# Sums of squared queries and keys by two rounded matrix products in place of one fp32 product

## The chip, the cores and the metric

The kernel runs on one core of one Trainium2 chip. The metric is the device time of one launch in microseconds (us). Three runs of the kernel before took 2116.46, 2117.44 and 2120.59 us; their median, 2117.44 us, is the time before.

## The reference

One step of a decoder trunk: an RMS norm, one input projection, three token mixers in parallel (HGRN2, gated DeltaNet, mLSTM), a gated merge, an output projection and a feed-forward block, for 1024 prompt tokens and 8 sequences of 4 sample tokens, with 1024 model columns and 4 heads of 128. What the change touches is the front of the gated DeltaNet mixer: a causal convolution of width 4 over the 12 column tiles of key, query and value (128 columns each), a SiLU, and for the eight tiles of key and query a division by the length of each head's row:

```python
def l2n(x):
    return x * lax.rsqrt(jnp.sum(x * x, -1, keepdims=True) + EPS)

conv = sum(buf[:, j:j + t_len] * cw[j] for j in range(CONV_W))
conv = jax.nn.silu(conv)
cq, ck, cv = jnp.split(conv, 3, axis=-1)
o_gd, S1_gd = gdn_scan(l2n(heads(cq)) * HEAD_DIM ** -0.5, l2n(heads(ck)), heads(cv), beta, logg, S0_gd)
```

The delta rule that follows solves, for each chunk of tokens, a unit triangular system made of the products of the normed keys.

## The kernel before, in words

All activations are held transposed: 128 columns of the model on the partitions, the T = 1056 tokens (1024 + 32) along the free dimension, in three groups of GN = 352. Each engine runs one written-out program in order; the engines meet only through counting semaphores, and a wait holds up all that stands behind it on its engine. Nothing reorders work at run time.

**Dense tiles.** The input projection is a sequence of column tiles. `dense` (L435 to L454) computes a tile on TensorE: for each of three token groups, 8 k-steps of three products (high x high, high x low, low x high of operands cut into a rounded part and a remainder), 72 products of 352 columns, all at L451. The groups go alternately to two PSUM banks, which ScalarE (ACT) empties (`evac_proj`, `evac_conv`: L526, L529, L530, later L470). The weights of the next tile are rounded by ACT (`make_hi`, L425) and their remainder is taken by GpSimd (POOL, `make_lo`, L431).

**The convolution stage.** `conv_program` runs over the dense tiles t = 4 to 16 and pairs each with conv tile c = t - 4, whose projection was dense tile c + 2. Its steps for one c, all in `conv_post`:
- VectorE (DVE): four taps (L562, L565 three times) and a clamp (L567), started a tile early, for c + 1 ("conv"); then the product with the sigmoid (L581, L582, "cs"); then the norm of the tile before (L606, "qn").
- ACT: three activations that make the sigmoid (L570 to L574); after the first bank of the dense tile is emptied, logarithm and exponential of the sums (L601, L603, "rs", for c - 1) and the squares of this tile (L588, "sq"); then the other two banks.
- TensorE: after the 72 products of the dense tile, the sums of squares ("nq", L594): three products of a matrix of ones with the squares, so that the sum over the partitions lands on every partition. Both operands are fp32, and the profile shows two matrix instructions for each product.
- SyncE (SP) stores the finished tile (L609) and loads weights.

Only the tiles c = 0 to 7 (`NORMED`) have squares, sums and norms. For c = 1 DVE and ACT also prepare decay factors between conv tiles (`inverse_decay`, L682 to L692), and for c = 1 to 4 TensorE multiplies the normed keys of head c - 1 with themselves ahead of its sums (`inverse_blocks`, L705), which waits for the norm of that head and for DVE's use of the head before; DVE takes the results in its turn of c + 1 (L713, eight small products). SP writes the finished blocks out and reads them back (L728, L731, `ld` and `b_a`), and POOL then solves the triangular blocks in 31 dependent steps (`inverse_steps`, L754 and L757) between its weight remainders, from tile c = 6 on. DVE transposes the result (L762, `inverse_turned`), SP stores it, and the gated DeltaNet mixer starts from it; its first chunk loads `d_t`, `d_tt`, `d_z`, `d_bc` on SP in that order, and ACT empties dense banks (L470) behind exponentials of `d_de` (L1608).

The stretch of conv tile c on TensorE is thus: dense tile, blocks (c = 1 to 4 only), sums. On DVE, in the order of `conv_program`: conv of c + 1, cs of c, qn of c - 1, decay (c = 1), blocks (c = 2 to 5). Buffers: `u_q` holds the squares of one tile; `u_qh`, new with the change, lies in the arena under the buffers of the row stage, which `rows_done` waits for; `u_ql`, new as well, is the place of `u_q` itself, so that the remainder is written over the squares.

Of the kernel before, what the change touches and what calls it, by code (L numbers as in the profile page):

```python
# [126 lines left out]
def build(nc, xT, w_proj, w_half, w_full, w_dn, par, con, rowpar, segrow, m0, conv0, st_ml, st_mn, st_gd, st_hg,  # L127
# [8 lines left out]
    with ExitStack() as ctx:  # L136
        def sb(name, shape, dt=F32):
            return ctx.enter_context(nc.sbuf_tensor(name, shape, dt))
# [7 lines left out]
        stage = sb("stage", [P, 2, T])  # L146
        prm = sb("prm", [P, PC_ALL])
        cst0 = sb("cst0", [P, CC_NEGP])
        ident, ones = cst0[:, CC_ID:CC_ID + P], cst0[:, CC_ONE:CC_ONE + P]


# [84 lines left out]
        with ExitStack() as a:  # L236
# [5 lines left out]
            u_q = arena(a, "u_q", [P, T])  # L242
            u_r = arena(a, "u_r", [P, T])
        with ExitStack() as a:
            arena(a, "xn_gap3", [P, 2 * KT * T])
            g_x = arena(a, "g_x", [P, 3 * N4])
            g_sg = arena(a, "g_sg", [P, 3 * N4])
            g_sl = arena(a, "g_sl", [P, 3 * N4])
            g_k = arena(a, "g_k", [P, N4])
            g_lf = arena(a, "g_lf", [P, N4])  # L250
            g_b = arena(a, "g_b", [P, N4])
            g_m = arena(a, "g_m", [P, N4])
            g_e2 = arena(a, "g_e2", [P, 2, N4])
            g_in = arena(a, "g_in", [P, 3 * N4])
            g_v = arena(a, "g_v", [P, N4])
            g_dq = arena(a, "g_dq", [P, 7 * 256])
            g_kl = arena(a, "g_kl", [P, 7 * N4])
            g_dk = arena(a, "g_dk", [P, 7 * 256])
            g_ql = arena(a, "g_ql", [P, 7 * 256])
            g_vt = arena(a, "g_vt", [P, N4])  # L260
            g_S = arena(a, "g_S", [P, N4])
            g_Ss = arena(a, "g_Ss", [P, DEC_BATCH, H, HD])
            gx_h = arena(a, "gx_h", [P, 4 * H * NS])
            g_lg = arena(a, "g_lg", [P, 6 * N4])
            g_rl = arena(a, "g_rl", [P, CH])

            g_vx = g_kl
            g_oc = g_lg[0:NS, 2 * N4:3 * N4]
            g_qm = g_lg[:, 3 * N4:3 * N4 + DEC_BATCH * (H * NS + DEC_SEQ)]
            g_bks = [g_x[:, 0:N4], g_dq[:, N4:2 * N4]]  # L270
            g_rrs = [g_rl, g_m[:, N4 // 2:N4 // 2 + CH]]


            g_long = [[g_lg[:, m * N4:(m + 1) * N4] for m in range(6)],
                      [g_x[:, 0:N4], g_sg[:, N4 // 4:N4], g_k, g_lf, g_b, g_x[:, N4:2 * N4]]]
# [43 lines left out]
        with ExitStack() as a:  # L319
            arena(a, "xn_gap5", [P, 2 * KT * T])  # L320
            arena(a, "b_gap", [P, 2 * CONV_LEN])
            b_t = arena(a, "b_t", [P, 32, 32])
            arena(a, "b_gap0", [P, 10624 - 2 * CONV_LEN - 1024])
            b_l = arena(a, "b_l", [P, NCH, H, 32])
            b_e = arena(a, "b_e", [P, NCH, H, 32])
            b_u = arena(a, "b_u", [P, 256])
            arena(a, "b_gap1", [P, 17800 - 12672 - 256])
            b_tt = arena(a, "b_tt", [P, 32, 32])
            b_a = arena(a, "b_a", [P, 32, 32])
        with ExitStack() as a:  # L330
            arena(a, "xn_gap6", [P, 2 * KT * T])
            arena(a, "t_gap", [P, 27648 - 2 * N4 - 32])
            d_t0 = arena(a, "d_t0", [P, N4])
            d_tt0 = arena(a, "d_tt0", [P, N4])
        with ExitStack() as a:
# [150 lines left out]
        def conv_names(c):  # L486
            return f"a{c} b{c} c{c} d{c} x{c}"

        def silu_names(c):
            return f"s{c} t{c}"  # L490

        cv_dve = steps("cv_dve", " ".join([conv_names(0)] + [(conv_names(c + 1) + " " if c + 1 < NCONV else "") + silu_names(c) + (f" n{c - 1}" if 0 < c <= NORMED else "")
                                                             for c in range(NCONV)]))
        cv_act = steps("cv_act", " ".join(f"e{c} l{c} s{c}" + (f" u{c - 1} v{c - 1} w{c - 1} r{c - 1}" if 0 < c <= NORMED else "") + (f" q{c}" if c < NORMED else "")
                                          for c in range(NCONV)))
        cv_pool = steps("cv_pool", "z " + " ".join(f"h{c}" for c in range(NBUF)) + " p0 s0 " + " ".join(
            (f"h{c + NBUF} " if c + NBUF < NCONV else "") + f"p{c + 1} s{c + 1}" for c in range(NCONV - 1)))
# [48 lines left out]
        def conv_post(kind, eng, op, c):  # L546
# [37 lines left out]
            if op == "sq":  # L584
                eng.wait_ge(*cv_dve.after(f"t{c}"))
                if c:
                    eng.wait_ge(*cv_pe.after(f"n{c - 1}"))
                eng.activation(u_q[:, :], o, ACT.Square).then_inc(*cv_act.step(f"q{c}"))  # L588
            if op == "nq":
                eng.wait_ge(*cv_act.after(f"q{c}"))  # L590
                if c:
                    eng.wait_ge(*cv_act.after(f"w{c - 1}"))
                for g in range(TG):
                    i = eng.matmul(M[3 + g][:, 0:GN], ones, u_q[:, cols(g)], start=True, stop=True)  # L594
                i.then_inc(*cv_pe.step(f"n{c}"))
            if op == "rs":
                eng.wait_ge(*cv_pe.after(f"n{c}"))
# [13 lines left out]
        def conv_program(kind, eng):  # L611
# [5 lines left out]
            if kind == "dve":  # L617
                post("conv", 0)
                for c in range(NCONV):
                    if c + 1 < NCONV:  # L620
                        post("conv", c + 1)
                    post("cs", c)
                    if 0 < c <= NORMED:
                        post("qn", c - 1)
                    if c == 1:
                        inverse_decay(kind, eng)
                    if 2 <= c < 2 + H:
                        inverse_blocks(kind, eng, c - 2)
                inverse_turned(kind, eng)
            if kind == "pool":  # L630
                conv_tails(eng, 0)
# [3080 lines left out]
        @block.vector  # L3712
        def _(dve):

            dve.wait_ge(const_ld, 32)
            logits = prm[:, PC_LB:PC_LB + H]
            dve.tensor_tensor(lbt[:, 0, :], logits, logits, ALU.subtract).then_inc(*lb_dve.step("d"))
            dve.wait_ge(*lb_act.after("e"))
            dve.reciprocal(lbt[:, 2, :], lbt[:, 1, :]).then_inc(*lb_dve.step("r"))
            dve.wait_ge(*lb_dve.after("r"))  # L3720
            dve.tensor_tensor(lbt[:, 3, :], lbt[:, 1, :], lbt[:, 2, :], ALU.mult).then_inc(*lb_dve.step("n"))
            dve.wait_ge(*lb_dve.after("n"))
            dve.tensor_tensor(lbt[:, 4, :], lbt[:, 3, :], lbt[:, 3, :], ALU.subtract).then_inc(*lb_dve.step("lb"))
            dve.wait_ge(*lb_dve.after("lb"))
            dve.tensor_scalar(lbt[:, 5, :], lbt[:, 4, :], -1.0, 1.0, ALU.mult, ALU.add).then_inc(*lb_dve.step("om"))
            dve.wait_ge(*lb_dve.after("om"))
            dve.wait_ge(*lb_act.after("ln"))
            for k in range(KT):
                first_sum("dve", dve, k)
            norm_scale("dve", dve, "1", xin, nrs[:, :], (nsq[:, :], ntmp[:, :]), PC_N1)  # L3730
            mix_program("dve", dve)
            merge_all("dve", dve)
            for d in range(KT):
                out_proj("dve", dve, d)
            feed_forward("dve", dve)
# [110 lines left out]
```

## Time and profile before

| | |
|---|---|
| median of three runs | 2117.44 us (2116.46 to 2120.59) |
| the profiled execution's own time | 2115.05 us |
| its span in the profile | 2113.2 us |
| TensorE busy | 2072.4 us, 98% of the span |
| VectorE / ScalarE / GpSimd busy | 1187.0 / 889.6 / 940.9 us |
| convolution stage (dense tiles 4 to 16) | about 71.5 to 225 us from the span's start |

Times in the views are counted from the start of the span. The profile models the end of a matrix instruction, so neighbouring ones overlap in it; the distance from start to start is what they cost the engine. A timeline row gives the start, the duration, engine, line, operation, tiles and shapes, the number merged (x4), and in brackets the idle time ahead of it and what ended that. In the chain of waits a row is a start, a length and an operation: the chain is followed back from the last instruction to what released each step.

### The profile page before, as it was taken

What the parts mean: (1) busy time and instruction counts of PE and PEld (TensorE: products, weight loads), DVE (VectorE), ACT (ScalarE), POOL (GpSimd) and SP (SyncE); (2) the same over time, 40 slices, a digit from 0 to 9 for tenths busy, and PEclk for the clock granted to TensorE, in tenths of its full rate; (3) what the DMA queues carried; (4) which work ended last, traced back from release to release, by engine and by line L of the source; (5) the groups of instructions that cost most, each with busy time, mean ns of one, the idle gap of its engine ahead of it and who ended that gap; (6) DMA issues with size and microseconds to landing.
All of it is one profiled execution on the core that took longest, in us unless ns stands there. A gap on an engine that the chain in (4) does not pass through costs nothing.

```text
span 2113.2 us, 39502 instructions
## 1 busy us (share of the span) xinstructions
PE 2072.4 (98%) x14742; PEld 1998.3 (95%) x14742; DVE 1187.0 (56%) x1883; ACT 889.6 (42%) x1696; POOL 940.9 (45%) x736
## 2 busy tenths in 40 slices
PE   7999999999999999999999999999999999999997
PEld 6999999999899999899999899999999999999996
DVE  5788433343765655234445456577545458766665
ACT  5555333333355655133333233335444445444434
POOL 2338722222311211321213222228867777988886
PEclk9999999999999999999999999999999999999999
DMA  4214546352335242265643454324444447544422
GB/s 176 74 63 131 167 141 199 117 152 69 102 121 156 85 129 71 92 211 146 192 132 100 159 179 143 128 86 140 150 148 139 158 169 257 168 134 147 135 89 88
DMA packets 229927, 287.68 MB, mean 136 GB/s; under 512 B 42190, under 2 KB 163570, under 8 KB 229670
## 3 DMA queue, kind: packets, MB, share of 16 engines
q1 hardware_dynamic: 202700, 244.70, 37.2%
q10 hardware_dynamic: 27098, 41.23, 5.3%
q8 instruction: 84, 1.38, 0.3%
q14 instruction: 45, 0.37, 0.1%
HBM read 194.66 MB, written 91.21 MB: 135 GB/s over the span
## 4 chain that ended last, share of the span: by engine, by line
PE 76%; POOL 7%; issue 6%; DVE 4%; DMA 4%; ACT 2%; SPq 2%; ACTq 0%; DVEq 0%; POOLq 0%
PE D L451 38%; PE PB L3022 26%; POOL w_lo L431 1%; POOL b_t L757 1%; PE MM L1325 1%; POOL b_u L754 1%; DVE u_x L565 1%; DMA w_raw<-in_w_half 1%; DMA d_bc<-rowd 1%; POOL lw_lo L2960 1%; POOL ring_lo L2960 0%; DMA g_in<-proj 0%; PE MM L1924 0%; POOL w_lo L2960 0%; DMA acc<-resid 0%
## 5 line engine op out<-in xcount | busy, mean ns | idle before, releaser
L451 PE MATMUL D<-xn_hi,w_hi 128*128 128x352 f32 x1992 | 664.0, 333 | 5.9 <-ACT stage L470 4.4
L451 PE MATMUL D<-xn_lo,w_hi 128*128 128x352 f32 x1992 | 643.4, 323 | 0.0
L451 PE MATMUL D<-xn_hi,w_lo 128*128 128x352 f32 x1992 | 643.1, 323 | 0.0
L431 POOL TENSOR_TENSOR w_lo<-w_raw,w_hi 128x1024 fp32r<-128x1024 f32 (+1 forms) x105 | 244.5, 2328 | 827.0 <-ACT w_hi L425 827.0
L451 PEld LDWEIGHTS D<-xn_hi,w_hi 128*128 128x128 f32 x1992 | 374.8, 188 | 24.3 <-issue 16.4
L451 PEld LDWEIGHTS D<-xn_lo,w_hi 128*128 128x128 f32 x1992 | 375.0, 188 | 4.7 <-issue 3.8
L451 PEld LDWEIGHTS D<-xn_hi,w_lo 128*128 128x128 f32 x1992 | 374.9, 188 | 0.0
L3022 PE MATMUL PB<-x_hi,w_hi 128*128 128x264 f32 x876 | 250.3, 286 | 5.9 <-ACT stage L3058 2.8
L3022 PE MATMUL PB<-x_hi,w_lo 128*128 128x264 f32 x876 | 249.9, 285 | 0.0
L3022 PE MATMUL PB<-x_lo,w_hi 128*128 128x264 f32 x876 | 249.8, 285 | 0.0
L3022 PE MATMUL PB<-x_lo,ring_hi 128*128 128x264 f32 x860 | 244.6, 284 | 0.0
L3022 PE MATMUL PB<-x_hi,ring_lo 128*128 128x264 f32 x860 | 244.5, 284 | 0.0
L3022 PE MATMUL PB<-x_hi,ring_hi 128*128 128x264 f32 x860 | 244.3, 284 | 0.0
L3191 DVE TENSOR_TENSOR acc<-acc,PB 128x264 f32<-128x264 f32 x336 | 139.5, 426 | 109.3 <-PE PB L3022 103.5
L470 ACT ACTIVATE stage<-D 128x352 f32<-128x352 f32 x177 | 80.6, 459 | 233.5 <-PE D L451 214.6
L3022 PEld LDWEIGHTS PB<-x_hi,w_hi 128*128 128x128 f32 x876 | 165.7, 189 | 6.9 <-issue 5.4
L425 ACT ACTIVATE w_hi<-w_raw 128x1024 fp32r<-128x1024 f32 (+1 forms) x105 | 100.6, 958 | 161.0 <-PE D L451 117.8
L3022 PEld LDWEIGHTS PB<-x_hi,w_lo 128*128 128x128 f32 x876 | 165.6, 189 | 0.0
L3022 PEld LDWEIGHTS PB<-x_lo,w_hi 128*128 128x128 f32 x876 | 165.6, 189 | 0.0
L3022 PEld LDWEIGHTS PB<-x_hi,ring_hi 128*128 128x128 f32 x860 | 162.0, 188 | 0.1
L3022 PEld LDWEIGHTS PB<-x_hi,ring_lo 128*128 128x128 f32 x860 | 161.9, 188 | 0.0
L3022 PEld LDWEIGHTS PB<-x_lo,ring_hi 128*128 128x128 f32 x860 | 161.8, 188 | 0.0
(594 smaller groups left out, 3719.8 us busy)
## 6 DMA issues: line engine op xcount, KB each, us to landing
w_raw<-in_w_proj SPq DMA_DIRECT2D x73, 512.0 KB, 3.7
proj<-stage ACTq DMA_DIRECT2D x60, 528.0 KB, 2.7
hd<-stage SPq DMA_DIRECT2D x64, 264.0 KB, 2.5
f_rs<-hd SPq DMA_DIRECT2D x50, 264.0 KB, 2.8
stage<-hd SPq DMA_DIRECT2D x48, 264.0 KB, 2.8
w_raw<-in_w_full SPq DMA_DIRECT2D x24, 512.0 KB, 4.5
stage<-proj SPq DMA_DIRECT2D x23, 528.0 KB, 3.5
hd<-f_rs SPq DMA_DIRECT2D x32, 264.0 KB, 2.1
```

Of the source, the lines that this page charges most:

```text
L425: nc.scalar.activation(w_hi[t.slot][:, 0:kt, :], buf[:, 0:kt * P].rearrange("p (k m) -> p k m", m=P), ACT.Copy).then_inc(w_hi_made, 1)
L431: nc.gpsimd.tensor_tensor(w_lo[t.slot][:, 0:kt, :], raw(t)[0][:, 0:kt * P].rearrange("p (k m) -> p k m", m=P), w_hi[t.slot][:, 0:kt, :].bi ...
L451: last = nc.tensor.matmul(D[b][:, 0:GN], w[t.slot][:, k, :], x, start=(k == 0 and n == 0), stop=(k == kt - 1 and n == 2))
L470: nc.scalar.activation(stage[:, t.slot, g * GN:(g + 1) * GN], D[t.bank(g)][:, 0:GN], ACT.Copy).then_inc(bank_free[t.bank(g)], 1)
L565: eng.scalar_tensor_tensor(x, conv_in(c)[:, j + 1:j + 1 + CONV_LEN], tap(j + 1), x, ALU.mult, ALU.add).then_inc(*cv_dve.step(f"{now}{c}"))
L754: pool.tensor_tensor(part, b_a[:, k + 1:BLK, k:k + 1].to_broadcast([P, n, k + 1]), b_t[:, k, 0:k + 1].unsqueeze(1).to_broadcast([P, n, k + ...
L757: pool.tensor_tensor(b_t[:, k + 1:BLK, 0:k + 1], b_t[:, k + 1:BLK, 0:k + 1], part, ALU.subtract).then_inc(*iv_pool.step(f"t{k}"))
L1325: i = eng.matmul(level(j, keys)[:, at:at + hf], hn(g_kl, j * N4)[:, h, keys], g_ql[:, j * HF + at:j * HF + at + hf], start=True, stop=True)
L2960: pool.tensor_tensor(w_slot(s, i, True), w_from(s, i), w_slot(s, i, False).bitcast(F32), ALU.subtract).then_inc(fw_pool, 1)
L3022: made = pe.matmul(to, w[:, k, :], x, start=fresh and k == 0 and j == 0, stop=k == len(ks) - 1 and j == 2, skip_group_check=True)
L3191: dve.tensor_tensor(to, to, bank8(bank_of(s, i, n)), ALU.add).then_inc(f_dve, 1)
```

## The change

The squares are made twice by ACT: once in fp32 into `u_q` and once more into `u_qh`, whose type is rounded fp32 (F32R). DVE subtracts the second from the first ("lq") and writes the remainder, also F32R, over `u_q`. TensorE multiplies the ones, now an F32R copy made once by DVE at its start, with the rounded part and then with the remainder, adding both into the same bank: six F32R products for each tile in place of three fp32 ones. On DVE the new step stands at the end of its turn of c, behind qn of c - 1, the decay and the blocks; TensorE's sums wait for it instead of for ACT's squares. ACT's first squares wait for `rows_done`. Two zeroed tiles, `d_t0` and `d_tt0`, lie 96 elements lower in the arena.

```diff
+        ones_r = sb("ones_r", [P, P], F32R)
...
+            u_ql = arena(a, "u_ql", [P, T], F32R)
...
+            u_qh = arena(a, "u_qh", [P, T], F32R)
...
                 if c:
                     eng.wait_ge(*cv_pe.after(f"n{c - 1}"))
+                else:
+                    rows_done(eng)
                 eng.activation(u_q[:, :], o, ACT.Square).then_inc(*cv_act.step(f"q{c}"))
+                eng.activation(u_qh[:, :], o, ACT.Square).then_inc(*cv_act.step(f"h{c}"))
+            if op == "lq":
+                eng.wait_ge(*cv_act.after(f"h{c}"))
+                eng.tensor_tensor(u_ql[:, :], u_q[:, :], u_qh[:, :].bitcast(F32), ALU.subtract).then_inc(*cv_dve.step(f"o{c}"))
             if op == "nq":
-                eng.wait_ge(*cv_act.after(f"q{c}"))
+                eng.wait_ge(*cv_dve.after(f"o{c}"))
                 if c:
                     eng.wait_ge(*cv_act.after(f"w{c - 1}"))
                 for g in range(TG):
-                    i = eng.matmul(M[3 + g][:, 0:GN], ones, u_q[:, cols(g)], start=True, stop=True)
+                    eng.matmul(M[3 + g][:, 0:GN], ones_r[:, :], u_qh[:, cols(g)], start=True, stop=False)
+                    i = eng.matmul(M[3 + g][:, 0:GN], ones_r[:, :], u_ql[:, cols(g)], start=False, stop=True)
                 i.then_inc(*cv_pe.step(f"n{c}"))
...
                     if 2 <= c < 2 + H:
                         inverse_blocks(kind, eng, c - 2)
+                    if c < NORMED:
+                        post("lq", c)
                 inverse_turned(kind, eng)
...
             dve.wait_ge(const_ld, 32)
+            dve.tensor_copy(ones_r[:, :], ones).then_inc(*cv_dve.step("one"))
```

## Rows read from the trace of the kernel before

**Rows 1.** The page, part 1: busy us of each engine.
```profile
PE 2072.4 (98%) x14742; PEld 1998.3 (95%) x14742; DVE 1187.0 (56%) x1883; ACT 889.6 (42%) x1696; POOL 940.9 (45%) x736
```

**Rows 2.** Groups by line: busy us, mean ns of one, idle before them.
```profile
L588 ACT ACTIVATE u_q<-u_o 128x1056 f32<-128x1056 f32 x8 | 8.7, 1084 | 10.9 <-DVE u_o L582 10.9
...
L606 DVE TENSOR_TENSOR u_o<-u_o,u_r 128x1056 f32<-128x1056 f32 x8 | 10.0, 1250 | 2.1 <-ACT u_r L603 2.1
```

**Rows 3.** Timeline of TensorE: the sums of c = 0, blocks and sums of c = 1.
```profile
86.33 0.32 PE L451 MATMUL D<-xn_hi,w_lo 128*128 128x352 f32 x1
86.49 1.34 PE L594 MATMUL MM<-u_q,cst 128*128 128x352 f32 x4
...
88.43 0.32 PE L451 MATMUL D<-xn_lo,w_hi 128*128 128x352 f32 x1
...
99.81 1.95 PE L705 MATMUL MB<-u_o 128*128 128x128 f32 x16
101.59 1.35 PE L594 MATMUL MM<-u_q,cst 128*128 128x352 f32 x4
```

**Rows 4.** Waits of all engines, 55 to 240 us: total us, times, longest.
```profile
DVE u_x L562 <- ACT u_in L530: 16.3, 10, 3.1
...
PE MB L705 <- DVE b_l L713: 0.5, 1, 0.5
```

**Rows 5.** Timeline of VectorE at the start and in the convolution stage.
```profile
8.24 1.26 DVE L2367 TENSOR_TENSOR nsq<-nsq,ntmp 128x1056 f32<-128x1056 f32 x1 [3.33 <-ACT ntmp L2363]
...
70.16 4.10 DVE L565 SCALAR_TENSOR_TENSOR u_x<-u_in,prm,u_x 128x1080 f32<-128x1080 f32 x3
...
84.49 0.19 DVE L582 TENSOR_TENSOR u_o<-u_x,u_e 128x32 f32<-128x32 f32 x1
87.25 0.78 DVE L562 TENSOR_SCALAR u_x<-u_in,prm 128x1080 f32<-128x1080 f32 x1 [2.58 <-ACT u_in L530]
88.07 6.14 DVE L565 SCALAR_TENSOR_TENSOR u_x<-u_in,prm,u_x 128x1080 f32<-128x1080 f32 x3
...
94.88 1.22 DVE L581 TENSOR_TENSOR u_o<-u_x,u_e 128x1024 f32<-128x1024 f32 x1
...
101.62 1.23 DVE L688 TENSOR_TENSOR b_e<-b_e,cst 128x1024 f32<-128x1024 f32 x1
...
157.47 2.52 DVE L713 TENSOR_TENSOR b_l<-MB,b_e 32x128 f32<-32x128 f32 x8
...
182.91 1.48 DVE L581 TENSOR_TENSOR u_o<-u_x,u_e 128x1024 f32<-128x1024 f32 x1
```

**Rows 6.** Chain that ended last, 40 to 300 us: start, us, what.
```profile
166.61 3.66 DMA b_a<-ld
...
246.51 2.13 DVE b_tt L762
...
266.30 0.47 ACT stage L470
```

**Rows 7.** Waits of TensorE, 225 to 330 us: total us, times, longest.
```profile
PE D L451 <- ACT stage L470: 0.6, 1, 0.6
```

**Rows 8.** Timeline of GpSimd, 170 to 240 us.
```profile
175.93 3.47 POOL L431 TENSOR_TENSOR w_lo<-w_raw,w_hi 128x1024 fp32r<-128x1024 f32 x1 [1.39 <-ACT w_hi L425]
...
183.39 1.36 POOL L754 TENSOR_TENSOR b_u<-b_a,b_t 128x156 f32<-128x156 f32 x1
...
189.25 2.44 POOL L431 TENSOR_TENSOR w_lo<-w_raw,w_hi 128x1024 fp32r<-128x1024 f32 x1 [0.40 <-ACT w_hi L425]
...
238.95 0.46 POOL L754 TENSOR_TENSOR b_u<-b_a,b_t 128x156 f32<-128x156 f32 x1
```

**Rows 9.** Timeline of TensorE near the start: a long wait.
```profile
23.10 0.63 PE L2417 MATMUL MM<-xn_hi,w_hi 128*128 128x352 f32 x1 [2.56 <-DVE xn_lo L2462]
```

**Rows 10.** Windows of 2 us: busy us by engine (x count), granted clock, DMA share, GB/s.
```profile
22.00:24.00 2.00, 0.90 (x3) 0.85 (x4) 2.00 (x4) 0.50 (x1) 2.00 (x5) 0.77 0.38 152
24.00:26.00 2.00, 2.00 (x9) 1.73 (x8) 2.00 (x5) 1.55 (x4) 0.46 (x1) 0.50 0.00 0
```

More of the change, by code:

```diff
@@ L244, in build @@
         with ExitStack() as a:
+            arena(a, "xn_gap16", [P, 2 * KT * T])
+            arena(a, "ul_gap", [P, 6 * T + 2 * CONV_LEN])
+            u_ql = arena(a, "u_ql", [P, T], F32R)
+        with ExitStack() as a:
             arena(a, "xn_gap3", [P, 2 * KT * T])
@@ L326, in build @@
             b_u = arena(a, "b_u", [P, 256])
-            arena(a, "b_gap1", [P, 17800 - 12672 - 256])
+            u_qh = arena(a, "u_qh", [P, T], F32R)
+            arena(a, "b_gap1", [P, 17800 - 12672 - 256 - T])
             b_tt = arena(a, "b_tt", [P, 32, 32])
@@ L331, in build @@
             arena(a, "xn_gap6", [P, 2 * KT * T])
-            arena(a, "t_gap", [P, 27648 - 2 * N4 - 32])
+            arena(a, "t_gap", [P, 27648 - 2 * N4 - 128])
             d_t0 = arena(a, "d_t0", [P, N4])
@@ L490, in silu_names @@
             return f"s{c} t{c}"
-        cv_dve = steps("cv_dve", " ".join([conv_names(0)] + [(conv_names(c + 1) + " " if c + 1 < NCONV else "") + silu_names(c) + (f" n{c - 1}" if 0 < c <= NORMED else "")
+        cv_dve = steps("cv_dve", " ".join(["one", conv_names(0)] + [(conv_names(c + 1) + " " if c + 1 < NCONV else "") + silu_names(c) + (f" n{c - 1}" if 0 < c <= NORMED else "") + (f" o{c}" if c < NORMED else "")
                                                              for c in range(NCONV)]))
-        cv_act = steps("cv_act", " ".join(f"e{c} l{c} s{c}" + (f" u{c - 1} v{c - 1} w{c - 1} r{c - 1}" if 0 < c <= NORMED else "") + (f" q{c}" if c < NORMED else "")
+        cv_act = steps("cv_act", " ".join(f"e{c} l{c} s{c}" + (f" u{c - 1} v{c - 1} w{c - 1} r{c - 1}" if 0 < c <= NORMED else "") + (f" q{c} h{c}" if c < NORMED else "")
                                           for c in range(NCONV)))
```

## The prediction

> **What bounds the kernel now.** I read the page first: TensorE is busy 98% of the span [rows 1], so a microsecond taken from its path should be a microsecond of the result, unless a wait takes its place. I then read the groups by line for the sums of squares and their neighbours [rows 2], TensorE's timeline for what the sums cost from start to start [rows 3], the waits of the stage [rows 4], and VectorE's timeline for where the new step falls [rows 5]. In the stage TensorE hardly waits (0.5 us once for DVE in [rows 4]), while DVE waits 16.3 us in ten places for ACT's emptied banks, 3.1 us at the longest. Last I followed the chain of waits past the stage. There it leaves TensorE: from about 160 us it runs over SP, a transfer that ends at 170.3, POOL's triangular steps and DVE's transpose at 246.51, then transfers, and returns by ACT's bank at 266.30 [rows 6], where TensorE waits 0.6 us [rows 7]. TensorE never idles long, yet it is no longer alone in setting the end: what it gains before 266 us without the triangular steps ending earlier turns into a longer wait there.
>
> **What the change removes.** The sums of c = 0 start at 86.49; the second dense product after them starts at 88.43, the first one pitch of 0.16 (86.33 to 86.49) before that, at 88.27: 1.78 us for six matrix instructions, 0.297 each [rows 3]. After it there are six F32R products of 352 columns, the shape and type of the dense ones, so 6 x 0.16 = 0.96 us. Saved: 0.82 us a tile, 8 x 0.82 = 6.6 us.
>
> **What it adds.** ACT: a second Square, 1.08 us [rows 2], eight times. DVE: a subtraction of two 128x1056 fp32 tiles, the shape of L606, 1.25 us [rows 2], eight times. TensorE's new wait is for that subtraction. So between the product with the sigmoid and the sums there now lie two Squares and a subtraction (3.4 us with hand-overs) instead of one Square, and on DVE the subtraction stands behind all else of its turn. ACT's wait for the row stage costs nothing: TensorE's and DVE's later waits on the same events are long past, and ACT reaches it at 84.7. The copy of the ones (128x128, once) lies in DVE's first microseconds; I find no row of that shape; it lies above nothing and below the 0.78 us of a one-input pass over 1080 columns, and either is hidden by the 3.33 us that DVE waits for ACT ahead of 8.24 [rows 5]. Without that cover it would cost its length once. The move of two zeroed tiles issues nothing new.
>
> **Tile by tile.** I write the starts that the rows give and shift them.
> - c = 0: DVE ends the product at 84.68 [rows 5]; Squares on ACT follow, to 86.8; subtraction to 88.05. TensorE was at its sums at 86.49 and now stands 1.6 us. ACT's banks behind the Squares come 1.0 us late, and DVE's next conv starts at 88.0 instead of 87.25.
> - c = 1: the decay comes first: DVE's last decay product ended at 102.85 [rows 5], now 103.5; subtraction to 104.75. TensorE, one late by 0.8, ends its blocks at 102.4 and stands 2.4 us.
> - c = 2: DVE's conv (7.6 us: 87.25 to 94.88 [rows 5]), product and norm (2.4), the first blocks (2.5, as L713 in [rows 5]) and the subtraction follow from 104.7: blocks to 117.2, subtraction to 118.5. TensorE: dense tile 105.8 to 117.3 (72 x 0.16), blocks need DVE's, to 119.1; no stall at the sums, and the 0.5 us stall of before is nearly gone.
> - c = 3, 4: a turn of DVE is 7.6 + 2.4 + 2.5 + 1.25 = 13.8 us, one of TensorE 11.55 + 1.78 + 0.96 = 14.3. DVE's idle [rows 4] takes the subtraction; remainders at 132.3 and 146.1, TensorE there at 133.4 and 147.7. No stall.
> - c = 5: TensorE has no blocks any more, DVE still has the last: they end at 159.9 as before (157.47 + 2.52 = 159.99 [rows 5]), subtraction to 161.2. TensorE is there at 160.2: 1.0 us stall.
> - c = 6: 173.5 against 173.75: none. c = 7: the Squares follow a product that ends at 184.2; remainder at 187.55, TensorE at 186.25: 1.3 us.
>
> The stalls come to 1.6 + 2.4 + 1.0 + 1.3 = 6.3 us against 6.6 saved and 0.5 of an old stall: TensorE leaves the stage 0.9 us ahead (188.6 instead of 189.5 at the end of the last sums).
>
> **What becomes of the 0.9.** The triangular steps start from DVE's last blocks, which do not move. POOL then waited 1.39 us at 175.93 and 0.40 us at 189.25 for rounded weights that follow TensorE's tiles [rows 8]; a TensorE ahead by 0.4 and then 1.0 us gives back up to 0.8. Against it: a POOL step of 156 elements takes 0.46 us alone and 1.36 us beside DVE's product of two tiles at 182.91 [rows 5, 8]: 0.9 us lost, and I take 1.0 for each subtraction. Two of the new subtractions, c = 6 and c = 7, fall into POOL's steps. The first loss lies inside the 1.39 us wait, the second (about 1.0) does not: -0.8 + 1.0 = +0.2 us. The Trainium skill (GPSIMD Engine Reference, Key points) says that GpSimd shares its SBUF interfaces with VectorE and that instructions with two SBUF inputs contend; by that each subtraction would hold POOL up, and the trace agrees with its 1.36 against 0.46.
>
> The sum is +0.2 us. It is made against the profiled execution, 2115.05 us (span 2113.2 and 1.9 around it); the median of the runs lies 2.4 us above that one. So 2117.44 + 0.2 = 2117.6 us. The bounds of this case: POOL loses nothing to the subtractions and gains its full waits, -0.9; both losses count and the first stalls end worse by a microsecond, +2.
>
> **The rivals.**
> - *The saving stays.* If a path of slack lets DVE give the remainder before TensorE asks, all 6.6 us stay: 2110.9. For it: DVE is only 56% busy [rows 1] and waits 16.3 us here [rows 4]. Against it: the waits lie behind the subtraction in program order for c = 0, 1 and 7, and the chain leaves TensorE after 160 us [rows 6].
> - *VectorE becomes the bound.* Each subtraction meets POOL's weight remainder, as conv taps do now: three L565 take 4.10 us without it and 6.14 with it [rows 5], so +2.0 us. With 1.25 + 2.0 at c = 1 to 4, DVE's turn is 15.8 us, 1.5 above TensorE's. The four collisions add 8 us, DVE's leftover idle takes 2, so the last blocks end some 6 us late, POOL's 1.39 us wait takes its share, and the end moves by about 4.6: 2122.0. It decides where the subtraction starts later than the weights' Copy on ACT ends. By my times this happens at c = 1 alone, and at c = 2 and 3 it ends 0.6 to 1 us before. A collision also spares the tap that had it.
> - *The clock falls.* After TensorE stood 2.56 us, released at 23.10 [rows 9], the granted clock was 0.77 in 22 to 24 us and 0.50 in 24 to 26 [rows 10], that is down to 1.2 of 2.4 GHz: (0.23 + 0.50) x 2 = 1.5 us lost. If the 2.4 us stall at c = 1 does the same, the 1.5 us is carried to DVE's last blocks and in part to POOL: 2117.6 + 1.5 = 2119.1. The Trainium skill (TensorE: Matmul & The Clock Gate, Part 1) says that an idle TensorE is set to half rate. Against it here: TensorE is busy without a break on either side of the stall, where near the start it was not.
> - *The change does not do what it says:* the new products take two instructions each, as fp32 does now, so twelve of 0.16 to 0.297, no saving and the same stalls, of which POOL's waits hide a part: 2 to 5 us slower, 2121. Against it: the dense products in the same type show one instruction each.
>
> **How the numbers follow.** A measurement of this kernel tells a change of about 0.2%, 4.2 us, from none. The forecast has 0.82 and the clock 0.06, both within it. The saving that stays has 0.05; VectorE as the bound has 0.05, and 0.04 of that beyond 4.2 us; the two-instruction case has 0.02, half of it beyond. Faster 0.05, slower 0.05, same 0.90. The range takes the forecast's -0.9 and +2 from 2117.44, in which the clock's +1.5 lies, and the scatter of a median of few runs, about 2 us to either side (the three lie 1.0 below and 3.2 above theirs): 2114.5 to 2121.5.
>
> **What would show it.** Right: L594 shows 48 instructions of about 0.32 us; waits of TensorE for DVE's remainder of 1.6 and 2.4 us at c = 0 and 1 and about 1 us at c = 5 and 7, none at 2 to 4; the wait at ACT's bank near 266 grows to 1 to 2 us; the last POOL step ends within 1 us of 246.5. Wrong: no wait at the sums (the saving stays), or subtractions of over 2 us at c = 2 to 4 and blocks that end after 162 us (VectorE binds), or a granted clock under 1 near 105 us.

## The result, and the profile after

The kernel after took 2122.18 us (median of 20 runs, 2118.4 to 2125.27) against 2117.32 us for the kernel before in the same series: a ratio of 1.0025, 95% interval 1.0018 to 1.0031 (worked out over the single runs, so not exactly that of the two medians). It is slower by 4.9 us, where "the same" was forecast with 0.90. The profiled execution took 2123.26 us, with a span of 2121.5.

**The cheap sums are there, and so are the four waits.** Part 1 of the page of the kernel after, busy us of each engine:

```profile
PE 2070.7 (98%) x14742; PEld 2000.7 (94%) x14742; DVE 1198.3 (56%) x1892; ACT 896.1 (42%) x1704; POOL 936.3 (44%) x736
```

Its groups by line (busy us, mean ns of one, idle time before):

```profile
L600 DVE TENSOR_TENSOR u_ql<-u_q,u_qh 128x1056 fp32r<-128x1056 f32 x8 | 12.3, 1541 | 4.2 <-ACT u_qh L597 4.0
L619 DVE TENSOR_TENSOR u_o<-u_o,u_r 128x1056 f32<-128x1056 f32 x8 | 10.0, 1251 | 2.6 <-ACT u_r L616 2.6
L596 ACT ACTIVATE u_q<-u_o 128x1056 f32<-128x1056 f32 x8 | 8.7, 1086 | 10.8 <-DVE u_o L588 10.8
L597 ACT ACTIVATE u_qh<-u_o 128x1056 fp32r<-128x1056 f32 x8 | 8.6, 1070 | 0.0
```

Against [rows 1] TensorE's busy time fell by 1.7 us and the span grew by 8.3, so the loss is waiting. Against [rows 2] one line is out of step: the subtraction (L600) has a mean of 1541 ns, where the norm of the same shape (L619) keeps its 1251; the second Square (L597) costs 1.07 us beside the 1.09 of the first (L596), as forecast. The longest row of TensorE's waits between 55 and 245 us (total, times, longest) names the same instruction:

```profile
PE MM L606 <- DVE u_ql L600: 8.2, 4, 4.3
```

TensorE's timeline has the four places, the sums of c = 0, 1, 5 and 7:

```profile
88.32 0.43 PE L606 MATMUL MM<-u_qh,ones_r 128*128 128x352 f32 x1 [1.46 <-DVE u_ql L600]
...
107.14 0.66 PE L606 MATMUL MM<-u_qh,ones_r 128*128 128x352 f32 x1 [4.25 <-DVE u_ql L600]
107.60 0.49 PE L607 MATMUL MM<-u_ql,ones_r 128*128 128x352 f32 x1
107.89 0.49 PE L606 MATMUL MM<-u_qh,ones_r 128*128 128x352 f32 x1
...
110.53 0.33 PE L457 MATMUL D<-xn_hi,w_lo 128*128 128x352 f32 x1
110.70 0.32 PE L457 MATMUL D<-xn_hi,w_hi 128*128 128x352 f32 x1
...
165.41 0.43 PE L606 MATMUL MM<-u_qh,ones_r 128*128 128x352 f32 x1 [1.10 <-DVE u_ql L600]
...
192.11 0.43 PE L606 MATMUL MM<-u_qh,ones_r 128*128 128x352 f32 x1 [1.43 <-DVE u_ql L600]
```

Three of the four stalls are what was forecast (1.46, 1.10 and 1.43 against 1.6, 1.0 and 1.3), and c = 2, 3, 4 and 6 have none. The one at c = 1 is 4.25 us instead of 2.4. And behind it the matrix instructions come 0.29 us apart (107.60 to 107.89) instead of 0.16-0.17 (110.53 to 110.70). The windows of one microsecond show why; their column after the five engines' busy times is the granted clock:

```profile
106.00:107.00 1.00, 0.00 (x0) 0.00 (x0) 1.00 (x1) 0.21 (x1) 1.00 (x1) 1.00 0.00 0
107.00:108.00 1.00, 0.86 (x3) 0.86 (x4) 0.96 (x3) 0.00 (x0) 0.96 (x3) 0.56 0.00 0
108.00:109.00 1.00, 1.00 (x5) 1.00 (x4) 1.00 (x1) 0.00 (x0) 0.00 (x0) 0.50 0.00 0
109.00:110.00 1.00, 1.00 (x5) 1.00 (x5) 0.96 (x2) 0.00 (x0) 0.00 (x0) 0.50 0.00 0
110.00:111.00 1.00, 1.00 (x6) 1.00 (x5) 0.96 (x2) 0.00 (x0) 0.00 (x0) 0.73 0.00 0
```

From 107 to 110.5 us TensorE ran at 1.2 of its 2.4 GHz. Why the stall is 4.25 us stands in the timelines at that place. VectorE's:

```profile
102.53 1.22 DVE L703 TENSOR_TENSOR b_e<-b_e,cst 128x1024 f32<-128x1024 f32 x1
103.67 3.41 DVE L600 TENSOR_TENSOR u_ql<-u_q,u_qh 128x1056 fp32r<-128x1056 f32 x1
107.00 0.77 DVE L568 TENSOR_SCALAR u_x<-u_in,prm 128x1080 f32<-128x1080 f32 x1
...
116.55 1.26 DVE L619 TENSOR_TENSOR u_o<-u_o,u_r 128x1056 f32<-128x1056 f32 x1 [2.64 <-ACT u_r L616]
...
120.27 1.26 DVE L600 TENSOR_TENSOR u_ql<-u_q,u_qh 128x1056 fp32r<-128x1056 f32 x1
...
161.56 2.52 DVE L728 TENSOR_TENSOR b_l<-MB,b_e 32x128 f32<-32x128 f32 x8
```

POOL's:

```profile
103.03 2.94 POOL L437 TENSOR_TENSOR w_lo<-w_raw,w_hi 128x1024 fp32r<-128x1024 f32 x1 [9.22 <-ACT w_hi L431]
```

POOL's remainder of the weights began at 103.03, the subtraction 0.64 us later, and it ended 1.1 us after POOL's instruction did (107.08 against 105.97): 3.41 us instead of 1.26. The kernel before has the same collision. POOL's instruction ran from 102.12 there, and the victim was the first tap of the next conv tile, for which TensorE does not wait at that moment. VectorE of the kernel before:

```profile
102.76 2.91 DVE L562 TENSOR_SCALAR u_x<-u_in,prm 128x1080 f32<-128x1080 f32 x1
...
111.72 1.25 DVE L606 TENSOR_TENSOR u_o<-u_o,u_r 128x1056 f32<-128x1056 f32 x1
```

And POOL of the kernel before:

```profile
102.12 2.98 POOL L431 TENSOR_TENSOR w_lo<-w_raw,w_hi 128x1024 fp32r<-128x1024 f32 x1 [7.84 <-ACT w_hi L425]
```

So VectorE loses no more to POOL than before; the change put the one instruction that TensorE needs into the place of the one that it does not. The norm of c = 1 comes 4.8 us later (116.55 against 111.72), and VectorE now waits 2.64 us for ACT there: the delay came back to it through TensorE's sums. The last blocks come 4.1 us later (161.56 against 157.47 in [rows 5]), and the chain of waits carries that on (start, us, what):

```profile
170.92 3.66 DMA b_a<-ld
...
251.07 2.13 DVE b_tt L777
...
272.10 2.67 PE D L457 x15
```

Against [rows 6] the load of the triangular system is 4.3 us late, the transpose 4.6, and TensorE, released by ACT's bank, 5.3. The row of the kernel before for that:

```profile
266.81 2.68 PE D L451 x15
```

The median moved by 4.9. The profiled span moved by 8.3; a second profile of the same kernel (below) has a span of 2116.9 with the same stall, so the rest differs from one execution to the next.

### The profile page after: what moved, and what is told of

Read it like the earlier page. It is cut to its first block, busy times and chain, and to the rows that moved or that the text cites. A ratio compares the mean times of both kernels' runs of the same rounds, so it can differ in the third digit from the quotient of the medians.

```text
span 2121.5 us, 39522 instructions
## 1 busy us (share of the span) xinstructions
PE 2070.7 (98%) x14742; PEld 2000.7 (94%) x14742; DVE 1198.3 (56%) x1892; ACT 896.1 (42%) x1704; POOL 936.3 (44%) x736
## 4 chain that ended last, share of the span: by engine, by line
PE 81%; POOL 6%; DVE 5%; DMA 3%; issue 2%; ACT 2%; SPq 1%; ACTq 0%; DVEq 0%; POOLq 0%
PE D L457 41%; PE PB L3037 27%; PE MM L1340 2%; POOL b_t L772 1%; POOL b_u L769 1%; POOL w_lo L437 1%; DVE u_x L571 1%; DMA d_bc<-rowd 1%; PE MM L906 1%; PE MM L1939 1%; POOL lw_lo L2975 1%; POOL ring_lo L2975 0%; PE MB L1330 0%; DVE x_lo L3194 0%; POOL w_lo L2975 0%
## 5 line engine op out<-in xcount | busy, mean ns | idle before, releaser
L437 POOL TENSOR_TENSOR w_lo<-w_raw,w_hi 128x1024 fp32r<-128x1024 f32 (+1 forms) x105 | 239.3, 2279 | 837.0 <-ACT w_hi L431 837.0
```

Source lines behind the costliest of these rows:

```text
L437: nc.gpsimd.tensor_tensor(w_lo[t.slot][:, 0:kt, :], raw(t)[0][:, 0:kt * P].rearrange("p (k m) -> p k m", m=P), w_hi[t.slot][:, 0:kt, :].bi ...
```

## Experiments

Theory 1: at c = 1 the subtraction meets POOL's remainder of the weights; TensorE's stall grows to 4.25 us, its clock falls, and the late norm of c = 1 delays the triangular chain, which sets the end. Theory 2, the rival: the added steady load makes VectorE the bound of tiles c = 1 to 4, whatever happens in one place. All runs had five rounds beside the kernel before. The diffs are against the kernel after unless said otherwise. The table has, for each run, the start of the convolution stage on TensorE (its first dense product there), TensorE's stall at the sums of c = 1, the start of the transpose, and the start of the second group of eight 128x256 products of the delta stage, a mark of how late TensorE is behind the transpose; the last column is the ratio to the kernel before in the same series, over the single runs. All but the last two columns are read from one execution each.

| run | stage start | stall, us | transpose | delta mark | median, us | ratio |
|---|---|---|---|---|---|---|
| before | 71.03 | 0 | 246.51 | 282.88 | 2116.3 to 2117.3 | 1 |
| after | 71.22 | 4.25 | 251.07 | 288.19 | 2122.18 | 1.0025 |
| subtraction moved | 71.47 | 0 | 246.63 | 283.49 | 2115.75 | 0.9997 |
| POOL moved | 71.64 | 2.10 | 247.79 | 284.17 | 2116.99 | 1.0008 |
| stall filled | 71.06 | 0.19 | 249.61 | 286.33 | 2121.51 | 1.0026 |
| added work alone | 71.30 | 0 | 249.60 | 286.65 | 2121.17 | 1.0016 |
| sums late | 71.48 | 1.37 | 246.87 | 283.06 | 2117.85 | 1.0002 |
| sums late, subtraction moved | 71.57 | 0 | 247.32 | 284.24 | 2116.56 | 0.9996 |
| after, again | 71.51 | 4.26 | 252.63 | 289.31 | 2121.97 | 1.0025 |

The stage starts up to 0.6 us apart, ahead of the sums, and not by kernel: two profiles below, of the kernel before with POOL relieved, have 71.46 and 71.25. Small differences between transposes are therefore counted from the stage's start. So counted, the kernel after is 4.4 us late at the transpose (5.6 when run again), the stall filled 3.1, the added work alone 2.8, POOL moved 0.7, and the other three lie within 0.3 us of the kernel before. The ratios go the same way: the four late ones lie at 1.0016 to 1.0026, the four others at 0.9996 to 1.0008.

### The subtraction of c = 1 moved into a gap of VectorE

```diff
-                        inverse_decay(kind, eng)
+                        inverse_decay(kind, eng, lambda: post("lq", 1))
...
-                    if c < NORMED:
+                    if c < NORMED and c != 1:
                         post("lq", c)
...
                 eng.tensor_scalar(e, e, 0.0, None, ALU.max).then_inc(*iv_dve.step("g2"))
+                between()
                 eng.wait_ge(*iv_act.after("ex"))
```

> The changed kernel with one step moved: the remainder of c = 1 is taken between the second and third decay steps, where DVE waits 1.12 us for ACT, and no longer beside POOL's weight remainder. Theory 1 (one collision at c = 1 lengthens TensorE's stall to 4.25 us, the clock falls after it, and DVE's last blocks come 4.1 us late): the subtraction takes 1.26 us instead of 3.41, TensorE has no wait at the sums of c = 1, the clock stays at 1.00, DVE's last blocks start near 157.5 to 158 us and the transpose near 247 (251.07 in the changed kernel, 246.51 before); 2117 to 2118.5 us. Theory 2 (eight more Squares and subtractions make DVE and ACT the bound of the stage): the last blocks stay near 161.5 and the transpose near 251; 2121 to 2123 us.

Measured: 2115.75 us, ratio 0.9997 (0.9987 to 1.0007). VectorE's timeline of this run:

```profile
100.30 1.25 DVE L600 TENSOR_TENSOR u_ql<-u_q,u_qh 128x1056 fp32r<-128x1056 f32 x1
...
103.91 2.94 DVE L568 TENSOR_SCALAR u_x<-u_in,prm 128x1080 f32<-128x1080 f32 x1
...
112.90 1.25 DVE L619 TENSOR_TENSOR u_o<-u_o,u_r 128x1056 f32<-128x1056 f32 x1
```

The subtraction sits where VectorE waited for ACT's exponential, takes 1.25 us, and the tap is the victim again (2.94). TensorE does not wait at c = 1, its clock stays at 1.00, and the transpose is back at 246.63. All of the loss is gone by one move; eight subtractions are still done. Theory 2 falls as the cause. But the 6.6 us that the sums save do not appear either: TensorE waits 4.0 us at c = 0, 5 and 7, 1.1 at blocks, and 1.3 at ACT's bank behind the transpose.

### POOL's instruction moved behind the subtraction

```diff
                 if kind == "pool":
+                    if c == 2:
+                        eng.wait_ge(*cv_dve.after("o1"))
                     make_lo(eng, Tile(t + 1))
```

> The changed kernel with POOL's weight remainder of that tile held back until DVE's remainder of c = 1 is done. Theory 1: the subtraction takes 1.26 us, TensorE's stall at c = 1 falls from 4.25 to about 2.1 us, POOL's operation now meets DVE's conv (which gets its 2 us back), the norm of c = 1 starts near 113.9 if the clock stays at 1.00 and near 115.5 if it falls, and the transpose lies near 248.4; 2119 to 2120 us. Theory 2: no change, 251 and 2122 us.

Measured: 2116.99 us, ratio 1.0008 (0.9999 to 1.0017). VectorE's timeline of this run:

```profile
104.09 1.25 DVE L600 TENSOR_TENSOR u_ql<-u_q,u_qh 128x1056 fp32r<-128x1056 f32 x1
...
106.07 3.37 DVE L571 SCALAR_TENSOR_TENSOR u_x<-u_in,prm,u_x 128x1080 f32<-128x1080 f32 x1
```

TensorE's timeline:

```profile
105.39 0.43 PE L606 MATMUL MM<-u_qh,ones_r 128*128 128x352 f32 x1 [2.10 <-DVE u_ql L600]
```

Windows around it, the granted clock in the column named above:

```profile
104.00:106.00 2.00, 0.61 (x4) 0.61 (x5) 2.00 (x3) 1.94 (x3) 0.58 (x1) 1.00 0.00 0
106.00:108.00 2.00, 2.00 (x14) 2.00 (x14) 1.97 (x2) 0.63 (x1) 2.00 (x1) 1.00 0.00 0
```

This run is the world that the forecast described: a subtraction of 1.25 us at c = 1, a stall of 2.10 us (forecast 2.4), no fall of the clock. The last blocks come at 158.29 (+0.8), the transpose at 247.79 (+1.3); counted from the stage's start that is +0.2 and +0.7. The time is not told apart from the kernel before. The collision alone separates this run from the kernel after: POOL's remainder itself comes 2.4 us later, at 105.42, and TensorE does not wait for it.

### The stall filled, so that the clock stays

```diff
             if op == "nq":
-                eng.wait_ge(*cv_dve.after(f"o{c}"))
                 if c:
                     eng.wait_ge(*cv_act.after(f"w{c - 1}"))
+                if c == 1:
+                    for _ in range(26):
+                        eng.matmul(M[3][:, 0:GN], ones_r[:, :], xn_hi[:, 0, cols(0)], start=True, stop=True)
+                eng.wait_ge(*cv_dve.after(f"o{c}"))
```

> The changed kernel with 26 products more, whose result nothing uses, in TensorE's stall of c = 1, so that it does not idle there. Theory 1: the remainder still takes 3.41 us, but the granted clock stays at 1.00, the first token group of the next dense tile ends some 1.9 us earlier, the norm of c = 1 starts near 114.6 instead of 116.55 and the transpose near 249; 2119.5 to 2120.5 us. If the clock alone were the cause: transpose near 247, 2117.5 us. Theory 2: no change, transpose near 251, 2122 us.

Measured: 2121.51 us, ratio 1.0026 (1.0017 to 1.0035). TensorE's timeline of this run:

```profile
102.43 4.41 PE L606 MATMUL MM<-xn_hi,ones_r 128*128 128x352 f32 x26
107.03 0.43 PE L609 MATMUL MM<-u_qh,ones_r 128*128 128x352 f32 x1 [0.19 <-DVE u_ql L600]
```

The granted clock stays at 1.00 and the norm of c = 1 comes at 114.90 instead of 116.55. The transpose comes at 249.61; counted from the stage's start, it is 1.3 us before that of the kernel after and 2.4 after that of the run with POOL moved. Of the 4.4 us by which the transpose was late in the first profile, the clock thus has 1.3, the collision 2.4 and the rest 0.7; in the second profile of the kernel after, where the low clock lasted longer, the clock has 2.6. In the total time the clock's share is not seen: 2121.51 and 2122.18 are not told apart. And against the run with POOL moved the total grew by 4.5 us, where the delta mark moved by 2.2 (2.7 from the stage's start); what the other two are stays open.

### The added work without the cheap sums, and without TensorE's wait

```diff
-                eng.tensor_tensor(u_ql[:, :], u_q[:, :], u_qh[:, :].bitcast(F32), ALU.subtract).then_inc(*cv_dve.step(f"o{c}"))
+                eng.tensor_tensor(u_qh[:, :], u_q[:, :], u_qh[:, :].bitcast(F32), ALU.subtract).then_inc(*cv_dve.step(f"o{c}"))
...
-                eng.wait_ge(*cv_dve.after(f"o{c}"))
+                eng.wait_ge(*cv_act.after(f"q{c}"))
...
-                    eng.matmul(M[3 + g][:, 0:GN], ones_r[:, :], u_qh[:, cols(g)], start=True, stop=False)
-                    i = eng.matmul(M[3 + g][:, 0:GN], ones_r[:, :], u_ql[:, cols(g)], start=False, stop=True)
+                    i = eng.matmul(M[3 + g][:, 0:GN], ones, u_q[:, cols(g)], start=True, stop=True)
```

> The second Square and the subtraction stay (the remainder is written over the rounded part and not used); the sums are the fp32 products of before and wait for ACT's squares alone. Theory 1: the collision at c = 1 stays (3.4 us), but TensorE does not stall and the norm of c = 1 starts 1 to 1.5 us late; DVE wins that back by c = 4, the last blocks lie within 0.5 us of before and the transpose near 247.5; 2117.5 to 2119 us. Theory 2: DVE is the bound, the last blocks start after 161 us, 2121.5 us or more.

Measured: 2121.17 us, ratio 1.0016 (1.0007 to 1.0025): a miss, since the delay was expected to be made good by c = 4. The norm of c = 1 came at 113.95, 2.2 us late, by VectorE's order alone (the subtractions of c = 0 and 1 ahead of it; the tap got back what the collision took from the subtraction). TensorE's longest wait of this run up to 240 us:

```profile
PE MB L719 <- DVE b_l L727: 2.4, 1, 2.4
```

TensorE stood 2.4 us at the blocks of c = 2, and as each of its turns stayed as long as before (blocks 44.58 us from the first to the last head in both), nothing was made good: last blocks at 159.70, +2.2. In the kernel after, the same stretch takes 43.83 us, so that the cheaper sums pay back 0.75 us of the delay before the triangular chain starts (1.56 in the run with POOL moved, with 43.02), not 6.6. The collision is in this run too; the added work without it and without the cheap sums was not run. TensorE's clock stayed at 1.00 behind the 2.4 us.

### The sums late, behind the first group of the next dense tile

```diff
                     for g in range(TG):
                         dense(eng, Tile(t), g, None)
+                        if g == 0 and 0 < c <= NORMED:
+                            post("nq", c - 1)
...
-                    if c < NORMED:
-                        post("nq", c)
```

Alone, with the subtraction of c = 1 left in its collision:

> The changed kernel with the sums behind the first token group of the next dense tile, the remainder of c = 1 left where it collides. Theory 1: the subtraction still takes 3.4 us, TensorE waits under 1 us for it and the clock stays at 1.00; the last blocks start near 158 us and the transpose near 247.6; 2116.5 to 2118.5 us. If the collision on DVE does the harm without TensorE: last blocks near 161.5, transpose near 251, 2121 us or more.

Measured: 2117.85 us, ratio 1.0002 (0.9993 to 1.0011). The subtraction still takes 3.45 us (at 103.94), TensorE waits 1.37 us for it, the clock stays at 1.00 and the transpose is at 246.87. A second way to take the stall away also takes the loss away.

With the move of the subtraction as well:

> The remainder of c = 1 in the decay's gap, and TensorE's sums of c moved behind the first token group of the next dense tile, 3.85 us later in its program. Theory 1: TensorE has no wait for a remainder at all, the clock stays at 1.00, and TensorE is 4 to 6 us ahead of the kernel before at its last conv tile; but DVE's turns of 14 us then set the last blocks (within 1 us of 157) and the triangular steps the rest, so the transpose stays between 245 and 247 and TensorE waits 4 to 6 us longer between 250 and 275 us: 2114.5 to 2117 us, not told from before. If TensorE's own path sets the end, as the 98% suggest, the 6.6 us saved show: 2110 us.

Measured: 2116.56 us, ratio 0.9996 (0.9987 to 1.0005). No gain that can be measured. Two of TensorE's waits in this run:

```profile
PE MB L721 <- DVE b_l L729: 2.0, 1, 2.0
PE D L457 <- POOL w_lo L437: 1.4, 2, 1.0
```

None is left at the sums, but 2.0 us went to the blocks of c = 2, 1.4 to weights that POOL makes between its triangular steps, and the transpose stayed at 247.32. The clock did not stay at 1.00, as had been expected: it fell behind the wait at the blocks. TensorE's timeline there, and a window with the granted clock in the column named above:

```profile
116.83 2.79 PE L721 MATMUL MB<-u_o 128*128 128x128 f32 x16 [1.98 <-DVE b_l L729]
```

```profile
118.00:119.00 1.00, 1.00 (x7) 1.00 (x7) 1.00 (x1) 1.00 (x1) 1.00 (x1) 0.50 0.28 98
```

From the start of these blocks to the sums of c = 2 at 124.11 it took 7.3 us; the run with four remainders moved (below), which has the same order and no fall there, takes 5.7. So 1.6 us more of the saving went to the clock, behind a wait of 2.0 us that the late sums had left. The kernel after, run again in the same series, gave:

> The changed kernel as it is, beside the other two on one chip: the 3.4 us subtraction, the 4.2 us wait and the fall of the clock after it should be there again at c = 1, the transpose near 251; 2120.5 to 2123.5 us.

Measured: 2121.97 us, ratio 1.0025 (1.0015 to 1.0034), with a stall of 4.26 us at c = 1 and the clock at 0.50 until about 113.5 us, longer than in the first profile. The loss is the change's and not one series'.

### POOL relieved: where the saving went

The last four runs ask whether the saving is there at all. The first pair moves the weight remainders of the dense tiles 16 and 17 from POOL to VectorE, once in the run with late sums and early subtraction, once in the kernel before:

```diff
+        def lo_on_dve(dve, t):
+            dve.wait_ge(w_hi_made, t.number(plus=1))
+            dve.wait_ge(w_lo_made, t.number())
+            dve.tensor_tensor(w_lo[t.slot][:, :, :], raw(t)[0].rearrange("p (k m) -> p k m", m=P),
+                              w_hi[t.slot][:, :, :].bitcast(F32), ALU.subtract).then_inc(w_lo_made, 1)
...
+                    if c == 11:
+                        lo_on_dve(eng, Tile(SEG_HG + 12))
                     post("cs", c)
...
+                lo_on_dve(eng, Tile(SEG_HG + 13))
                 inverse_turned(kind, eng)
...
                 if kind == "pool":
-                    make_lo(eng, Tile(t + 1))
+                    if c < 11:
+                        make_lo(eng, Tile(t + 1))
...
+                    if c == 12:
+                        eng.wait_ge(w_lo_made, Tile(SEG_HG + 13).number(plus=1))
```

> The run with the early remainder of c=1 and the late sums, with the weight remainders of the dense tiles 16 and 17 (2.4 us each on POOL) taken by VectorE instead, which has gaps there, so that POOL's triangular steps run without them. Theory 1 (the collision at c=1 was the loss, and the saving of TensorE is capped by POOL's 76 us of triangular steps): the transpose of b_t comes about 3 us earlier, near 243.5 to 245, and as TensorE reaches the end of its dense tiles some 2 us sooner than in the kernel before, 1.5 to 4 us are gained in all: 2113 to 2115.5 us, ratio about 0.998 to 0.999. Theory 2 (VectorE's steady load bounds the stage): the two more operations on VectorE (1.3 to 3.4 us each) come on top, the transpose does not move by more than 1 us, the ratio is 1.000 to 1.002.

> The kernel before with the same two weight remainders moved from POOL to VectorE, nothing else. Theory 1: the transpose comes near 243.5 to 245 here too, but TensorE's own work up to there is what it was, so that only its waits around it (0.9 us in the profile of the kernel before) can go: 2115.5 to 2117.5 us, ratio 0.9992 to 1.0002. If this run gains as much as the one with the late sums, the gain there is POOL's relief and not the cheaper sums.

Measured: 2113.31 us with the late sums, ratio 0.9981 (0.9972 to 0.9990); 2114.71 us for the kernel before with POOL relieved, ratio 0.9993 (0.9984 to 1.0002). The transposes came at 244.64 and 244.14, as expected, and TensorE waits no more for what follows them. The other half of theory 1 missed: TensorE reached the delta stage's first products together in both (247.28 and 247.39). It had been 2.1 us ahead at the last bank of the conv tiles (210.88 against 212.99) and lost that here (TensorE's timeline of the run with late sums):

```profile
211.29 0.43 PE L457 MATMUL D<-xn_hi,w_hi 128*128 128x352 f32 x1 [0.44 <-POOL w_lo L437]
224.12 0.43 PE L457 MATMUL D<-xn_hi,w_hi 128*128 128x352 f32 x1 [1.02 <-POOL w_lo L437]
247.28 1.89 PE L1953 MATMUL MM<-d_qk 128*128 128x256 f32 x8
```

The two waits are 1.5 us. The lead of 2.1 had been cut before them as well: TensorE stood 2.00 us at the blocks of c = 2 here too, and its clock was at 0.50 from 118 to 121 us.

So the second pair moves the two remainders that TensorE waited for as well, again in both kernels (against the first pair):

```diff
-                    if c == 11:
-                        lo_on_dve(eng, Tile(SEG_HG + 12))
+                    if c in (9, 10, 11):
+                        lo_on_dve(eng, Tile(SEG_HG + c + 1))
...
-                    if c < 11:
+                    if c < 9:
                         make_lo(eng, Tile(t + 1))
```

> The run with the late sums and POOL's relief, with two more weight remainders moved to VectorE, those of the dense tiles 14 and 15 (counted as the first two were, 16 and 17). In that run TensorE was 2.1 us ahead of the kernel before with the same relief at the last bank of the conv tiles (210.9 against 213.0), then waited 0.4 and 1.0 us for these two remainders, which POOL makes between its triangular steps, and started its first matmul of the delta stage at 247.28 against 247.39. Theory 1 (the sums' saving is real, and goes to waits for POOL): both waits are gone, that matmul starts at 245.3 to 246, the transpose comes near 240 and TensorE waits nowhere behind it: 2111 to 2112.5 us, ratio 0.997 to 0.998. Rival (the sums give nothing, all gain is POOL's relief): the matmul stays at 247 or the gain is lost again before 282 us, and the time equals that of the kernel before with the same relief.

> The kernel before with all four weight remainders moved to VectorE. TensorE did not wait between 170 and 300 us with two of them moved, so by theory 1 two more give nothing: the first matmul of the delta stage at 247.4, 2114 to 2116.5 us, ratio 0.9985 to 1.000, over 1 us slower than the run with the late sums. By the rival both runs are equal within 0.5 us.

Measured: 2113.40 us with the late sums, ratio 0.9979 (0.9968 to 0.9990); 2115.86 us for the kernel before with the same relief, ratio 0.9992 (0.9982 to 1.0001). TensorE's timeline of the first:

```profile
243.15 1.89 PE L1953 MATMUL MM<-d_qk 128*128 128x256 f32 x8
...
277.31 1.89 PE L1953 MATMUL MM<-d_qk 128*128 128x256 f32 x8
```

Of the second:

```profile
247.19 1.89 PE L1937 MATMUL MM<-d_qk 128*128 128x256 f32 x8
...
281.35 1.89 PE L1937 MATMUL MM<-d_qk 128*128 128x256 f32 x8
```

TensorE is 4.0 us ahead of the kernel before with the same relief, at both marks (more than the 1.4 to 2.1 expected; 3.8 from the stage's start), and it waits for nothing between 170 and 300 us. Two things made the lead, and only one of them is POOL. At the last bank of the conv tiles, ahead of the place of the two waits, the lead is already 4.0 us (208.75 against 212.78), where the first pair had 2.1. In this run the same wait at the blocks of c = 2 was not followed by a fall of the clock:

```profile
116.32 2.02 PE L734 MATMUL MB<-u_o 128*128 128x128 f32 x16 [2.01 <-DVE b_l L742]
```

```profile
118.00:119.00 1.00, 1.00 (x10) 1.00 (x9) 1.00 (x1) 0.97 (x2) 1.00 (x1) 1.00 0.03 12
```

The two further moves touch only later tiles, so this is taken as luck of the profiled execution, worth the 1.6 us above. The other 2.0 us are what the first pair lost behind that bank, 1.5 of it in the two waits for POOL. Of the 6.6 us that the sums save, 1.5 more at the blocks than the kernel before (2.0 against 0.5) and 0.6 more at ACT's banks (1.4 against 0.8) would leave 4.5; where the remaining 0.7 went was not traced.

In the medians the pairs differ by 1.4 and 2.5 us, in the means by 2.5 and 2.7, with 95% intervals of 1.5 and 1.9 to either side: once POOL is relieved, some 2.5 us of the saving is time. The two further moves are not seen in the time at all (0.9981 and 0.9979), though the profiled lead went from 0.1 to 4.0 us. How a lead at this place becomes time is thus not settled here. In absolute time the first came out 0.9 us above the range expected for it, beside a kernel before that took 2117.0 in that series; its ratio is inside, 0.2% below the kernel before, where the kernel after lies 0.25% above it.

## Why the prediction was wrong

Its range ended at 2121.5 and the chance it gave to "slower" was 0.05.

- **The saving, right.** 48 instructions at 0.16 us in place of 0.297; the last pair shows 4.0 us of the 6.6 on TensorE in one profile.
- **The stalls at c = 0, 5 and 7 and none at 2, 3, 4, 6: right,** within 0.15 us each.
- **The stall at c = 1: wrong, and this is the step that failed.** It was worked out as "subtraction to 104.75" after the decay's end at 103.5, with 1.25 us for the subtraction. The start was right (103.67). The price was not: 3.41 us. The prediction had the rule in hand. Under the rival of a bound VectorE it priced a collision with POOL's remainder at +2.0 and wrote that "by my times this happens at c = 1 alone". It used that sentence to turn down a rival that needed four collisions, and did not put the one collision into its own sum. With the stall of the run that has no collision, 2.10, and 2.15 more for the subtraction it is 4.25, as measured. In the run without the collision the time, 2116.99 us, lies inside the range.
- **The clock: turned down by an argument that does not hold.** The forecast set the clock aside since TensorE was busy on either side of the stall. In the kernel after it was just as busy there and the clock fell, after 4.25 us. It stayed after the 2.10 us of the run with POOL moved, but in two runs with late sums it fell after 2.0. So the fall was possible in the forecast's own world too, and whether it comes is not settled by the length of the wait. The +1.5 us was near its share of the transpose in the first profile (1.3), and little more than half of it in the second (2.6). It was priced as a rival of its own, where in the kernel after it came with the collision; the two together were in none of the cases.
- **"DVE's last blocks do not move": wrong by the same step.** They moved by 4.1 us, 3.9 from the stage's start. In the run without the collision they moved by 0.2, so for the world of the forecast the sentence nearly holds.
- **The triangular steps: the sum right, partly by luck.** From the end of their load to the transpose it is 76.5 us against 76.2, the +0.2 forecast. But both of POOL's waits of [rows 8], 1.39 and 0.40 us, are gone, where at most 0.8 was to come back:

```profile
179.82 3.45 POOL L437 TENSOR_TENSOR w_lo<-w_raw,w_hi 128x1024 fp32r<-128x1024 f32 x1
...
195.00 3.44 POOL L437 TENSOR_TENSOR w_lo<-w_raw,w_hi 128x1024 fp32r<-128x1024 f32 x1
```

So the rest of the chain took 2.0 us longer, twice the 1.0 forecast, and the two misses cancel. How much of the 2.0 is the new subtractions was not run.

- **TensorE leaves the stage 0.9 us ahead: wrong by the same term.** Its last sums start at 192.11 with a stall, where the forecast had 187.6. (Its own terms, 6.6 and 0.5 less 6.3, also give 0.8 and not 0.9; nothing hangs on that.)
- **The rivals.** "VectorE becomes the bound" gave 2122.0, the time measured, but that is luck: it needed collisions at c = 1 to 4, and the subtractions of c = 2 to 4 took 1.26 us each. The two-instruction case did not happen. "The saving stays" needs POOL relieved and the sums moved, and then some 2.5 of the 6.6 us stay in the time.

On the collision the Trainium skill (SBUF — State Buffer, "SBUF: two separate sides") says that VectorE and GpSimd share a pair of ports: when a VectorE instruction with two inputs in SBUF meets a GpSimd instruction that reads SBUF, the one that starts first holds the pair for its whole length, and the other is blocked fully. The subtraction that began 0.64 us behind POOL's instruction and ended 1.1 us after it, while one by itself takes 1.26, agrees.

## What to carry to other kernels

When a step is inserted into an engine's order, write down what the neighbouring engine runs at that very moment and price the step beside it: a collision that costs nothing while its victim is off the path costs its full length, and then perhaps the clock, once the victim is what TensorE waits for. A rule that serves to turn down a rival belongs in the forecast's own sum too. A saving on an engine that is 98% busy is worth only what the next chain lets through; here, with the sums late and POOL relieved, some 2.5 of 6.6 us came through.

## What the runs showed of the hardware

- The same subtraction of two 128x1056 fp32 tiles took 1.25 to 1.26 us by itself and 3.40 to 3.47 us when it started within 0.7 us behind POOL's subtraction of two 128x1024 tiles. A one-input tap met the same fate: 2.91 us instead of 0.78.
- The length of a wait did not decide whether TensorE's clock fell. It fell to 1.2 GHz after 4.25 and 4.26 us without work (both profiles of the kernel after), but also after 1.98 and 2.00 us (sums late with the subtraction moved; the same with two remainders moved). It stayed at 2.4 GHz after 2.01 us at the same place (four remainders moved), after 2.10 us (POOL moved) and after 2.4 us (added work alone). Near the kernel's start it had fallen after 2.56 us [rows 9, 10].
- The fall had not one price either. In the kernel after the low clock ended 3.4 us after work resumed in one profile and about 6 us after in the other, with TensorE busy throughout.
